# Key products' chain one convolution chunk forward, the first eighth of the inverse recursion between the last two convolutions, the two inner joins parted by a query chunk

## The edit

The jobs `ss`, `sx`, `df`, `kk` each stand one C chunk earlier, and SyncE's stores with them: heads 5 to 7 are now all stored before the first query unit's load is issued. GpSimd's load of `Xt` (new job `xl`) and the first eighth of the recursion stand between chunks 14 and 15 of the C stage; before, the load came after the last chunk and the first eighth after query chunk 7. In the list of late jobs, `g2` of the first half and `g2` of the second have a query chunk between them, and between the second and `g3` stand three query chunks where there were two; the list is two places longer, so `xt` to the first `g2` come two query chunks earlier.

```diff
-    extra = {0: [("lt", 6), ("dec", 0)], 1: [("lt", 7), ("gc", 0)], 2: [("gt", 0)], 5: [("ss", 0)], 6: [("sx", 0)]}
-    extra[9] = [("ss", 1)]
-    extra[10] = [("sx", 1)]
+    extra = {0: [("lt", 6), ("dec", 0)], 1: [("lt", 7), ("gc", 0)], 2: [("gt", 0)], 4: [("ss", 0)], 5: [("sx", 0)]}
+    extra[8] = [("ss", 1)]
+    extra[9] = [("sx", 1)]
     for h in range(H):
-        extra.setdefault(6 + h, []).append(("df", h))
-        extra.setdefault(7 + h, []).insert(0, ("kk", h))
+        extra.setdefault(5 + h, []).append(("df", h))
+        extra.setdefault(6 + h, []).insert(0, ("kk", h))
+    extra[14] = [("xl", 0), ("inv", 0)]
     for u in range(2 * H):
         order.append(("C", u))
         order += extra.get(u, [])
     order.append(("Cend", 0))
-    extra = {7: [("inv", 0)], 9: [("inv", 1)], 10: [("inv", 2)], 11: [("qs", 0)], ...
+    extra = {9: [("inv", 1)], 10: [("inv", 2)], 11: [("qs", 0)], ...
 
-    late = [[("xt", 0), ("xt", 1)], [("xt", 2), ("xt", 3)], [("g1", 0), ("g1", 1)], [], [], [("g2", 0), ("g2", 1), ("s0", 0)], [], [("g3", 0)], [("g3", 1)], [], ...
+    late = [[("xt", 0), ("xt", 1)], [("xt", 2), ("xt", 3)], [("g1", 0), ("g1", 1)], [], [], [("g2", 0)], [("g2", 1), ("s0", 0)], [], [], [("g3", 0)], [("g3", 1)], [], ...
...
-            if u >= H + 4:
-                sp_key_products(sp, u - H - 4)
+            if u >= H + 3:
+                sp_key_products(sp, u - H - 3)
             sp.dma_start(raw[u], w_in[:, :, D + P * u:D + P * u + P]).then_inc(s_raw[u % N_RAW], 16)
-        sp_key_products(sp, 4)
-        sp_key_products(sp, 5)
+        for h in range(5, H):
+            sp_key_products(sp, h)
         for i, (name, width, parts) in enumerate(Q_UNITS):
-            if i in (1, 2):
-                sp_key_products(sp, 5 + i)
...
-        if kind == "Cend":
+        if kind == "xl":
             for i in range(2):
                 pool.wait_ge(s_nls[i], 16 * N_PIECES * (H // 2))
             pool.dma_start(wide(Xt.rearrange("p s j i -> p s (j i)")), scr["diag"].rearrange("b t h s j i -> (b t h) (s j i)")).then_inc(s_xl, 16)
+        if kind == "Cend":
             pool.wait_ge(s_chunk, 2 * H)
```

More of the change, by code:

```diff
@@ L125, in make_order @@
     order.append(("Cend", 0))
-    extra = {7: [("inv", 0)], 9: [("inv", 1)], 10: [("inv", 2)], 11: [("qs", 0)], 12: [("inv", 3)], 13: [("qk", 0)], 14: [("qk", 1), ("inv", 4)],
+    extra = {9: [("inv", 1)], 10: [("inv", 2)], 11: [("qs", 0)], 12: [("inv", 3)], 13: [("qk", 0)], 14: [("qk", 1), ("inv", 4)],
              15: [("inv", 5), ("inv", 6), ("inv", 7)], 16: [("qe", 0)], 17: [("nb", 0)]}
-    late = [[("xt", 0), ("xt", 1)], [("xt", 2), ("xt", 3)], [("g1", 0), ("g1", 1)], [], [], [("g2", 0), ("g2", 1), ("s0", 0)], [], [("g3", 0)], [("g3", 1)], [], [("f1", 0), ("f1", 1)], [], [("f2", 0), ("f2", 1)], [],
+    late = [[("xt", 0), ("xt", 1)], [("xt", 2), ("xt", 3)], [("g1", 0), ("g1", 1)], [], [], [("g2", 0)], [("g2", 1), ("s0", 0)], [], [], [("g3", 0)], [("g3", 1)], [], [("f1", 0), ("f1", 1)], [], [("f2", 0), ("f2", 1)], [],
             [("f3", 0), ("f1", 2)], [("f3", 1), ("f1", 3)], [("f2", 2), ("f2", 3)], [("f3", 2), ("kx", 0), ("vx", 0)], [("f3", 3)]]
```

## The program it belongs to

```python
# per chunk of 64 tokens and head, gated DeltaNet (q, k, v come from a convolution over 4 tokens and a SiLU)
kb = kc * bc[..., None]
L = jnp.where(tri_strict, jnp.einsum('bnhid,bnhjd->bnhij', kb, kc) * decay, 0.0)
eye = jnp.eye(C, dtype=q.dtype)
tinv = lax.linalg.triangular_solve(eye + L, jnp.broadcast_to(eye, L.shape), left_side=True, lower=True)
w = tinv @ (kb * eg[..., None])
u = tinv @ (vc * bc[..., None])
...
# then a scan over the chunks with the state S, the MLA branch, and
merged = jax.nn.sigmoid(g_a) * (u_a @ p['w_o_dn']) + jax.nn.sigmoid(g_b) * (u_b @ p['w_o_mla'])
y = x + gate[:, None, :] * (merged @ p['w_out'])
```

## Where the time went without the edit

| | us |
|---|---|
| measured, median of 3 runs | 790.77 (789.51 to 791.64) |
| the profiled execution's own time / span of its slowest core (core 4) | 792.8 / 791.0 |
| spans of the eight cores | 778.8 to 791.0 |
| TensorE busy on core 4 | 726.6 (92% of the span) |
| VectorE busy on core 4 | 445.6 (56%) |
| pause of TensorE inside `g2` (L836), on each of the eight cores | 3.6 to 4.9 |
| TensorE's wait for the inverse before `xt` (L829), cores 3, 5, 6 / the five others | 4.3, 2.1, 2.8 / 0 to 0.4 |
| VectorE on the first eighth of the inverse, core 4 | 6.2 (339.56 to 345.75) |
| stretch 387 to 401 us on core 4: TensorE's granted clock | 1.00 |
| stretch 401 to 411 us on core 4: TensorE busy / granted clock | 5.26 of 10.00 / 0.78 |

### Its profile

How to read it: one execution, slowest core, us unless ns; L and a number is a source line. 1 busy time by engine, 2 the same in 40 slices (tenths; PEclk the granted TensorE clock), 3 DMA queues, 4 the chain that set the end, 5 groups by cost and what they waited for, 6 DMA issues and landing times.

```text
span 791.0 us, 13656 instructions; the slowest of 8 cores (778.8 to 791.0 us)
## 1 busy us (share of the span) xinstructions
PE 726.6 (92%) x5307; PEld 615.4 (78%) x5307; DVE 445.6 (56%) x1043; ACT 267.8 (34%) x445; POOL 115.2 (15%) x117
## 2 busy tenths in 40 slices
PE   3479899999999999899879999999899879999998
PEld 0158898787888888899879999997677657366998
DVE  0634776756787986788731135555886603566221
ACT  4156334522345252113412234345444314333100
POOL 0155112312042121041000000001111011000000
PEclk9999999999999999999989999999999989999999
DMA  8992323222344364867785451116601421500285
GB/s 245 288 279 75 83 66 106 73 54 48 84 94 103 88 135 88 240 192 198 218 222 142 127 106 56 54 56 186 185 31 41 92 82 41 138 1 1 90 249 171
DMA packets 113120, 95.52 MB, mean 121 GB/s; under 512 B 29424, under 2 KB 105456, under 8 KB 112800
## 3 DMA queue, kind: packets, MB, share of 16 engines
q1 hardware_dynamic: 110368, 85.12, 39.8%
q0 software_dynamic: 2688, 9.54, 4.2%
HBM read 87.61 MB, written 7.03 MB: 120 GB/s over the span
## 4 chain that ended last, share of the span: by engine, by line
PE 71%; DVE 9%; DMA 8%; SPq 4%; ACT 3%; issue 3%; DVEq 2%; POOL 0%; ACTq 0%
PE PS L750 19%; PE PS L773 12%; PE PS L949 6%; PE PS L1087 4%; PE PS L737 3%; DMA region<-in_w_in 3%; DMA region<-in_w_out 2%; PE PS L721 2%; PE PS L890 2%; PE PS L886 2%; SPq L624 2%; PE PS L813 2%; PE PS L1050 2%; PE PS L1022 2%; DMA region<-in_w_ada 2%
## 5 line engine op out<-in xcount | busy, mean ns | idle before, releaser
L750 PE MATMUL PS<-region,region 128*128 128x512 f32 x768 | 177.9, 391 | 0.6 <-DVE region L1478 0.6
L750 PEld LDWEIGHTS PS<-region,region 128*128 128x128 f32 x768 | 143.1, 188 | 31.9 <-issue 1.7
L773 PE MATMUL PS<-Hq,region 128*128 128x148 f32 (+1 forms) x832 | 113.8, 296 | 5.6 <-DMA region<-in_w_in 3.7
L773 PEld LDWEIGHTS PS<-Hq,region 128*128 128x128 f32 x832 | 109.4, 194 | 7.1 <-DMA region<-in_w_in 4.5
L949 PE MATMUL PS<-region,region 128*128 128x512 f32 x384 | 95.0, 402 | 11.7 <-POOL region L1941 6.6
L949 PEld LDWEIGHTS PS<-region,region 128*128 128x128 f32 x384 | 72.2, 192 | 30.8 <-POOL region L1941 7.0
L1487 DVE SCALAR_TENSOR_TENSOR region<-PS,tab,region 128x148 f32<-128x148 f32 (+3 forms) x72 | 70.4, 978 | 5.5 <-issue 0.2
L1941 POOL TENSOR_TENSOR region<-region,region 128x512 fp32r<-128x512 f32 x16 | 22.1, 1386 | 228.9 <-ACT region L1351 228.9
L1087 PE MATMUL PS<-region,region 128*128 128x148 f32 x384 | 49.7, 290 | 0.5 <-DMA region<-in_w_out 0.3
L1087 PEld LDWEIGHTS PS<-region,region 128*128 128x128 f32 x384 | 48.6, 190 | 1.2 <-DMA region<-in_w_out 0.8
L737 PE MATMUL PS<-region,region 128*128 128x296 f32 x240 | 35.4, 308 | 1.2 <-ACTq L1144 1.2
(11 more groups left out here) (304 smaller groups left out, 1112.8 us busy)
## 6 DMA issues: line engine op xcount, KB each, us to landing
region<-in_w_in SPq DMA_DIRECT2D x20, 1024.0 KB, 7.8
region<-in_w_in SPq DMA_DIRECT2D x24, 512.0 KB, 5.2
region<-in_w_ada SPq DMA_DIRECT2D x16, 512.0 KB, 8.9
region<-in_x SPq DMA_DIRECT2D x8, 512.0 KB, 11.7
region<-scratch_gcum POOLq DMA_DIRECT2D x8, 512.0 KB, 5.8
region<-in_w_ada SPq DMA_DIRECT2D x4, 1024.0 KB, 5.6
region<-scratch_latT SPq DMA_DIRECT2D x16, 256.0 KB, 3.6
region<-in_w_o_dn SPq DMA_DIRECT2D x4, 1024.0 KB, 9.2
```

The costliest lines, as they stand in the source:

```text
L750: last = pe.matmul(PS[:, 2 * (u % 2) + b], w[u % 2][:, k], x[:, k, 512 * b:512 * b + 512], start=(k == 0 and first), stop=(k == KD - 1 and ...
L773: x = pe.matmul(PS[:, n % 4, 0:HQ - lo], w[:, k, P * half:P * half + P], Hq[:, k, lo:HQ], start=(k == 0), stop=(k == KD - 1))
```

## Timing with the edit

Change in run time: +1.5%.

The changed kernel took 802.89 us (median of 4 runs, 802.15 to 803.8), the kernel before 790.75 us in the same comparison: a ratio of 1.0153, 95% interval 1.0137 to 1.0169. It is slower by about 12 us. The spans of the eight cores in the profiled execution go from 790.0 to 802.0 us (before 778.8 to 791.0); their median rose from 785.4 to 796.9 us. In some executions, of the kernel before too, a few cores run at a lower granted clock and the time is longer; the ratios compare the other executions, and the waits of a profile with such cores are given for the rest.

A forecast was written before the change was run, and what follows sets the result against it. TensorE was taken to bound the kernel, busy nearly throughout the C and Q stages. The terms -5 (pause in `g2`) and +1.5 (held convolution) gave about -3.5 us: 787.2 us, range 783 to 792.

The forecast's parts named there:

- the pause credited with 4 to 6 us: Inside the two adjacent `g2`: after 202 of 256 matmuls TensorE stands 4.74 us; parting them should gain 4 to 6 us.
- TensorE bounds the stretch, and VectorE's work counts only where TensorE waits.: C and Q stages: TensorE is busy nearly throughout, so shifting VectorE's work gains only where TensorE waits.
- The first eighth overruns the point where the last convolution could start by 1 to 3 us, and costs 1 to 2.: End of C stage: load lands 313 to 314, VectorE's 4 to 6 us then overrun 317.2, delaying the third query chunk.
- The landing was taken as 8 to 9 us: Early load of the first eighth: issued near 305, landing in 8 to 9 us instead of 12.1, DMA engines being less busy.
- Some of it is absorbed where the weights are late anyway.: After the held last convolution: some of the 1 to 2 us cost is absorbed where the stream of weights is late.
- the clock behind the pause in the joins, 1.3 us: Two query chunks after the `g2` pause take 5.56 us against about 4.2 ordinarily; the clock drop costs about 1.3.
- Parted, the joins run without the pause, as the second-level joins do.: `g2` joins: `g3`, 128 matmuls set apart by query chunks, runs in 2.21 us without gap; parted `g2` should too.
- moves into the second join: Slower case: late load holds the last convolution by 6 us, instruction-supply pause moves to second `g2`; about 794 us, slower chance 0.12.
- The inverse ends some 4 us earlier and is wanted 4.2 us earlier: no change.: At `xt`: the inverse ends some 4 us earlier, but `xt` is wanted two chunks (4.2 us) earlier, so no change.

## Review

### Why the prediction was wrong

The prediction said 787.2 us, a gain of 3.5: 4 to 6 us from a pause of TensorE inside the two adjacent inner joins (`g2`) that parting them would end, less 1 to 2 us for the last convolution, held up by the first eighth of the inverse ahead of it. The kernel took 802.89 us, 12.1 more than before. The main cause is the first eighth: its input landed only about when the last convolution of the C stage (the key and value chunks) fell due, and VectorE's 4.2 us of work on its columns then stood ahead of that convolution, for which TensorE waits. With the key products' chain forward and the load and first eighth early, and the list of late jobs as before, the kernel was 9.1 us slower than the original; with only the chain forward it was 1.7 us slower. Those 7.4 us are the largest part of the loss. Two terms of the sum failed: the first eighth, priced at 1 to 2 us, cost 7.4, and the pause credited with 4 to 6 us stayed, so that parting the joins gained nothing.

- *TensorE bounds the stretch, and VectorE's work counts only where TensorE waits.* Right. Every microsecond of loss that was located lies in a wait of TensorE or in matmuls run at a lower clock behind one.
- *The first eighth overruns the point where the last convolution could start by 1 to 3 us, and costs 1 to 2.* The mechanism was right, the sizes were wrong. On the slowest core of the profile, core 2, the last chunk of the C stage was formed at 317.2 us and its convolution began at 322.8, an overrun of 5.7 us; TensorE's wait before the third query chunk rose from 1.7 to 7.2. Three terms of the sum were too small. The landing was taken as 8 to 9 us and took 10.4. From the end of the last key product to the issue of the load it took 7.5 us and not 6.4. And the end of the last chunk was held fixed at 317.2 while the load moved: with the key products gone from between the last two chunks, TensorE ran those chunks in 22.0 us without the 1.8 us between them, so the convolution was wanted that much sooner. Together they put the landing 1.3 us behind the end of the chunk instead of some 3.7 us ahead of it, and the whole 4.2 us of columns behind that; on the other cores the load landed between 1.8 us ahead of the end of the chunk and 0.4 us behind it. With the columns alone put back behind query chunk 7, VectorE still waiting for the load at that point, the kernel was 1.3 us slower than the original and TensorE's wait was 1.7 to 2.5 us: it is the columns for the most part, and not the wait for the load, that hold TensorE.
- *Some of it is absorbed where the weights are late anyway.* Missed, with the sign reversed. With the early eighth and the old late list, 3.1 to 5.9 us more of waiting for the convolution (median over six cores 4.6) became 7.4 us of kernel time, and TensorE's waits for weights between there and the joins did not shrink (median 2.6 us, against 1.9 with the chain alone). Most of the difference is the clock: the 160 query matmuls behind the longer wait took 22.2 to 23.2 us in that kernel, on the five cores where they stand in one row, instead of 20.7: about 2 more. In the changed kernel they took 22.1 to 23.7 over the eight cores, and 23.3 at a granted clock of 0.88 on the slowest. The prediction had priced the clock behind the pause in the joins, 1.3 us, and forgot it behind the wait that it forecast.
- *Parted, the joins run without the pause, as the second-level joins do.* Wrong, and this was the term with the positive sign. With only the late list changed the pause stayed on all eight cores, 3.9 to 5.9 us against 3.6 to 4.9, so none of the 4 to 6 us came. It stands at the same place of TensorE's instruction stream, right behind the 2351st matmul, on every core of the original, of the changed kernel and of all the others that were profiled; the joins moved around it. The second-level joins (`g3`), taken as free of pauses, were not quite so in the original: on two of the eight cores TensorE stood 0.25 us inside the second of them. The prediction named a held convolution together with a pause that "moves into the second join" as its way to end slower, and both happened, but it gave them too small a chance, 0.12, and too small a price, 794 us.
- *The inverse ends some 4 us earlier and is wanted 4.2 us earlier: no change.* Not quite. Ahead of the transposes TensorE waits 0 to 3.6 us in the changed kernel (2 us or more on 5 of 8 cores), 0 to 4.3 before (3 of 8). The inverse starts earlier, but behind a convolution that is late. With the longer list but without the early eighth that wait is 1.9 to 8.9 us and the kernel 6.7 us slower than the original, so the early eighth pays for part of what the longer list costs. The changed kernel lies about 3.0 us (1.0153 less 1.0115) over the one with the old list; the two were measured on different occasions and their intervals just overlap, so this share is the least certain.
- *Moving the chain costs TensorE nothing* was assumed without being said. It costs about 1.7 us: the second square sums now stand right behind the ninth chunk and its side jobs, and GpSimd, which squares the last key chunk, begins 0.4 us after that chunk's SiLU (2.4 on the slowest core, behind its work on the decays) and takes 1.9 us. TensorE waits 1.3 to 3.3 us for it. With that one square moved to ScalarE, where it took 1.1 us, the wait was 0.2 us and the kernel 0.5 us slower than the original; the intervals of the two kernels overlap.

What stays open: whether the pause is in fact the wait for a block of instructions, and why it was not shorter when a query chunk of 2.3 us stood inside the stretch ahead of it. On all 64 cores of the eight profiled kernels TensorE went on 1.2 to 1.6 us after the end of one instruction packet, which speaks for it, but no kernel was run that shifts the stream by itself. Of the 7.4 us, 4.6 of waiting and about 2 of lower clock are accounted for; the rest lies within the intervals.

### What to carry to other kernels

Work put ahead of a link of the critical chain, on an engine that works in program order, is free only if its own input is there well before that link is; here the input landed about as the link fell due, and 4.2 us of columns cost 7.4 us of kernel time. When a change moves a load and also takes work out of the stretch behind it, the deadline moves too: work out both ends again before taking the difference. A pause marked as waiting for nothing should be located by its count in the instruction stream on two kernels before it is put down to the code around it.

### What the runs showed of the hardware

- TensorE paused 3.6 to 5.9 us right behind the 2351st matmul of the program on every core of the kernel before, of the kernel with the parted joins alone and of the changed one, although what stands there moved by 32 matmuls. One packet of 16,384 bytes on the instruction queue fell into the pause, on one core among 1,574 others, and TensorE went on 1.2 to 1.6 us after it ended.
- On core 2 of the kernel before, a wait of 1.7 us left TensorE's granted clock at 1.00 for the next 160 matmuls (20.7 us). Waits of 4.1 to 7.3 us, in the two kernels with the early eighth, were followed by 22.1 to 23.7 us for the same 160 where these stood in one row; the slowest core's mean clock was 0.88 there. In between, with VectorE waiting for the load alone, waits of 2.0, 2.1 and 2.5 us on three cores were followed by 20.7, 22.4 and 20.7 us, so the length of a wait did not decide it by itself. The Trainium skill, page "TensorE: Matmul & The Clock Gate", section "What's actually happening", says that the clock has two levels, 1.2 and 2.4 GHz, set by how busy the engine has lately been; the fall behind the longer waits agrees with it.
